# An encoder layer with gathered experts: expert numbers copied four groups at a time, and the first steps of the second attention placed between the last six gather groups of tile 0

### What does this kernel compute?

```python
def chunk(xc):
    q = (xc @ w_query).reshape(TOK_CHUNK, PEER_HEADS, 2, PEER_HALF)
    s1 = jnp.einsum('thd,hkd->thk', q[:, :, 0], sub_keys_1, preferred_element_type=jnp.float32)
    s2 = jnp.einsum('thd,hkd->thk', q[:, :, 1], sub_keys_2, preferred_element_type=jnp.float32)
    v1, i1 = lax.top_k(s1, PEER_TOPK)
    v2, i2 = lax.top_k(s2, PEER_TOPK)
    ...
    g = jax.nn.softmax(vals, axis=-1)
    u = jnp.take(expert_u, experts, axis=0)
    vv = jnp.take(expert_v, experts, axis=0)
    a = jax.nn.gelu(jnp.einsum('td,thkd->thk', xc, u, preferred_element_type=jnp.float32), approximate=False) * g
    return jnp.einsum('thk,thkd->td', a.astype(vv.dtype), vv, preferred_element_type=jnp.float32)
```

### What does the change do?

It does three things.

- POOL: `numbers` copies the numbers of four groups at once (128x16) into one of two sides of `now` and waits for this copy; `gather_u` and `gather_v` no longer copy, and wait for the last of the four rows of a half buffer only.
- End of sequence 0's routing: PE, ACT and DVE take the first steps of the second attention (three projections, the transposes of the values, the first scores, the modulation of the input) between groups 26 to 31 of tile 0, not after them. DVE does its part of group 26 before the normalising.
- Start of the second routing on ACT: the places of the first two groups (26 and 27 of tile 3) stand ahead of the emptying of the query banks.

```diff
+            def numbers(tile, quad, side):
+
+                pool.tensor_copy(now[:, side, :, :].rearrange("p r k -> p (r k)"),
+                                 experts[:, tile % 2, ds(4 * GS * quad, 4 * GS)]).then_inc(now_set, 1)
+                pool.wait_ge(now_set, tile * (GPT // 4) + quad + 1)
+
+            def gather_u(tile, quad, r, side):
+
+                h, turn = r % 2, 2 * quad + (tile * GPT + r) // 2
+                pool.wait_ge(u_read[h * GS + GS - 1], turn)
                 fence()
...
-                for k in range(h * GS, (h + 1) * GS):
-                    pool.wait_ge(v_read[k], turn)
+                pool.wait_ge(v_read[h * GS + GS - 1], turn)
                 fence()
...
+                    with pool.Fori(0, GPT // 8 - 1) as i:
+                        for b in range(2):
+                            quad = 2 * i + (b + 1)
+                            first_three(tile, quad, 1 - b)
+                            numbers(tile, quad + 1, b)
+                            gather_u(tile, quad + 1, 0, b)
+                            gather_v(tile, quad, 3, 1 - b)
...
+            def attend_begin(s, rest):
+
                 pe.wait_ge(h_ready, 2 * C * s + C)
...
                 for x in range(3):
                     project_part(x)
+                    rest(1 + x)
                 turn_values()
-                first_scores(0)
+                rest(4)
+                pe.wait_ge(PA.emptied, used[PA].n)
+                pe.wait_ge(PV.emptied, used[PV].n)
+                scores(0, 0)
+                rest(5)
+
+            def attend(s):
+                scores(1, 0)
...
                 if s + 1 < SEQS:
                     squares_sum(s + 1, 0)
-                hook.rest()
+                    hook.rest_back(GPT - OVER)
+                    attend_begin(s + 1, lambda k: hook.rest_back(GPT - OVER + k))
+                    hook.own.end(hook.tile)
...
+            def attend_begin(rest):
+                rest(0)
+                empty(PA, backwards(qkv[0][0]), src=by_tile(PA), scale=DH ** -0.5)
+                rest(1)
+                empty(PV, qkv[0][1])
+                rest(2)
+                empty(PA, valueT)
+                rest(3)
+                empty(VB, qkv[0][2])
+                rest(4)
...
                 beside_route = RouteHooks(beside, routed, s)
+                beside_route.front(0, 0, 0)
+                beside_route.back(0, 0, 0)
+                beside_route.front(0, 0, 1)
                 empty(PA, qhalf[0])
                 empty(XA, qhalf[1])
...
+                    def rest(k):
+
+                        beside_route.rest_back(GPT - OVER + k)
+                        beside_route.rest_front(GPT - OVER + k + 1)
+
+                    beside_route.rest_front(GPT - OVER)
                     act.wait_ge(x_in, 16 * (s + 2))
                     norm_root(s + 1, 0, oaT)
-                beside_route.rest()
+                    attend_begin(rest)
+                    beside_route.rest_back(GPT - 1)
+                    beside_route.own.end(beside_route.tile)
...
+                    beside_route.rest_front(GPT - OVER)
                     dve.wait_ge(x_in, 16 * (s + 2))
                     normalise(oaT, oaT)
-                for j in range(2):
-                    dve.wait_ge(stage_out[j], 16 * NT * (s + 1))
-                beside_route.rest()
+                    modulate(s + 1, 0, oaT)
+                    for n in range(GPT - OVER + 1, GPT):
+                        beside_route.rest_front(n)
+                    beside_route.own.end(beside_route.tile)
```

More of the change, by code:

```diff
@@ L232, in rest, with rest_front, rest_back @@
         for n in range(GPT - OVER, GPT):
-            self.own.front(0, n, self.tile)
-            self.own.back(0, n, self.tile)
+            self.rest_front(n)
+            self.rest_back(n)
         self.own.end(self.tile)
+    def rest_front(self, n):
+        self.own.front(0, n, self.tile)
+    def rest_back(self, n):
+        self.own.back(0, n, self.tile)
 UNITS = (2 * NT, 2, 2)
@@ L717, in _ @@
                 pool.wait_ge(listed, HEADS * s + 1)
[L718 to L721, removed]
+                numbers(tile, 0, 0)
+                gather_u(tile, 0, 0, 0)
+                first_three(tile, 0, 0)
                 pool.wait_ge(listed, HEADS * s + 2)
-                gather_u(tile, 0, 4)
+                numbers(tile, 1, 1)
+                gather_u(tile, 1, 0, 1)
@@ L740, in _ @@
-                gather_v(tile, HEADS - 1, 3)
+                gather_v(tile, 0, 3, 0)
+                with pool.Fori(0, HEADS // 2 - 1) as i:
+                    for b in range(2):
+                        head = 2 * i + (b + 1)
+                        first_three(tile, head, 1 - b)
+                        pool.wait_ge(listed, head + (HEADS * s + 2))
+                        numbers(tile, head + 1, b)
+                        gather_u(tile, head + 1, 0, b)
+                        gather_v(tile, head, 3, 1 - b)
@@ L742, in _ @@
+                gather_u(tile, HEADS - 1, 1, 1)
+                gather_v(tile, HEADS - 1, 0, 1)
+                gather_u(tile, HEADS - 1, 2, 1)
+                gather_v(tile, HEADS - 1, 1, 1)
+                for j in range(2):
+                    pool.wait_ge(record_out[j], 16 * HEADS * (s + 1))
+                tile_loads(tile + 1)
+                gather_u(tile, HEADS - 1, 3, 1)
+                gather_v(tile, HEADS - 1, 2, 1)
+                gather_v(tile, HEADS - 1, 3, 1)
                 for tile in range(NT * s + 1, NT * (s + 1)):
@@ new lines, in project_part, with turn_values @@
+            def project_part(x):
+                bank = (PA, PV, PA)[x]
+                chunk_landed(x)
+                pe.wait_ge(bank.emptied, used[bank].n)
+                product(bank, lambda c: w[:, x, c * P:(c + 1) * P], lambda c: hT[:, c, :], C, first=True)
+            def turn_values():
+                pe.wait_ge(PA.emptied, used[PA].n)
+                pe.wait_ge(VB.emptied, used[VB].n)
+                for tile in range(NT):
+                    mm = pe.transpose(VB[:, tile * P:(tile + 1) * P], valueT[:, tile * P:(tile + 1) * P],
+                                      ident[:, :])
+                mm.then_inc(VB.filled, 1)
+                used[VB].up()
@@ new lines, in scores @@
+            def scores(tile, j):
+                q, k, v = qkv[j]
+                for x in range(2):
+                    pe.wait_ge(S[x].emptied, used[S[x]].n)
+                    rows = slice(x * DH, (x + 1) * DH)
+                    pe.matmul(S[x][:, :], q[rows, tile * P:(tile + 1) * P], k[rows, :],
+                              start=True, stop=True).then_inc(S[x].filled, 1)
+                    used[S[x]].up()
+            def attend_begin(s, rest):
+                pe.wait_ge(h_ready, 2 * C * s + C)
```

101 lines of the change are left out of this document (30 added, 71 removed).

### What did one profiled run look like?

How to read it: one execution, slowest core, us unless ns; L and a number is a source line. 1 busy time by engine, 2 the same in 40 slices (tenths; PEclk the granted TensorE clock), 3 DMA queues, 4 the chain that set the end, 5 groups by cost and what they waited for, 6 DMA issues and landing times.

```text
span 4701.6 us, 38570 instructions
## 1 busy us (share of the span) xinstructions
PE 3635.2 (77%) x9534; PEld 1681.4 (36%) x9534; DVE 2652.8 (56%) x6318; ACT 1086.7 (23%) x2432; POOL 2665.7 (57%) x2853
## 2 busy tenths in 40 slices
PE   8999997987887878787772896468866776776676
PEld 2444554433343334344341342234322222222222
DVE  1232113004887599997878768698854344444433
ACT  1344322001212254533331111012111111111111
POOL 0000000001887577778887767468777777777776
PEclk9999997998998888888785898689989888888888
DMA  7121221223999899999998888789999999999998
GB/s 265 58 65 51 67 63 29 78 71 142 357 345 324 295 337 327 335 345 339 348 338 286 327 329 313 259 296 353 335 334 357 334 350 336 334 343 345 339 333 299
DMA packets 475435, 1267.39 MB, mean 270 GB/s; under 512 B 56664, under 2 KB 186104, under 8 KB 472992
## 3 DMA queue, kind: packets, MB, share of 16 engines
q0 software_dynamic: 297888, 1084.10, 63.3%
q1 hardware_dynamic: 175680, 176.51, 12.0%
q10 hardware_dynamic: 1728, 5.24, 0.3%
HBM read 1250.85 MB, written 14.84 MB: 269 GB/s over the span
## 4 chain that ended last, share of the span: by engine, by line
POOL 31%; PE 28%; issue 19%; DVE 15%; DMA 4%; ACT 2%; POOLq 1%; SPq 0%; DVEq 0%; ACTq 0%
POOL vrows L700 16%; POOL urows L688 11%; PE bank_pa L781 7%; PE bank_pv L781 7%; DVE vsum L1491 5%; DVE urows L1450 3%; PE bank_xa L781 3%; POOL pad_p L667 2%; PE bank_xv L781 2%; POOL experts_now L681 2%; PE bank_o L803 1%; PE bank_xv L803 1%; DMA vrows<-in_expert_v,experts_now 1%; DMA urows<-in_expert_u,experts_now 1%; PE bank_s L853 1%
## 5 line engine op out<-in xcount | busy, mean ns | idle before, releaser
L1450 DVE CUSTOM_DVE_ANT_0 urows<-urows,h_tile 128x1024 f32<-128x1024 f32 x1024 | 1236.7, 1226 | 809.3 <-DMA urows<-in_expert_u,experts_now 781.3
L700 POOL DMA_INDIRECT vrows<-in_expert_v,experts_now x1024 | 1203.7, 1175 | 273.4 <-issue 238.1
L688 POOL DMA_INDIRECT urows<-in_expert_u,experts_now x1024 | 1112.1, 1086 | 307.1 <-issue 304.3
L781 PE MATMUL bank_pa<-hT,w 128*128 128x512 f32 x1792 | 835.2, 621 | 80.3 <-DMA w<-in_w_heads 39.9
L803 PE MATMUL bank_s<-vrows,vdiag 128*128 128x512 f32 x1024 | 555.5, 705 | 234.4 <-DMA vrows<-in_expert_v,experts_now 212.2
L716 POOL DMA_DIRECT2D h_tile<-h_tiles x2 | 1.3, 652 | 1113.6 <-DMA h_tiles<-region 1113.6
L803 PE MATMUL bank_o<-vrows,vdiag 128*128 128x512 f32 x768 | 450.7, 672 | 198.4 <-DMA vrows<-in_expert_v,experts_now 157.3
L781 PEld LDWEIGHTS bank_pa<-hT,w 128*128 128x128 f32 x1792 | 351.0, 200 | 532.9 <-issue 474.3
L1164 ACT ACTIVATE vdiag<-ident,weights 128x128 f32<-128x128 f32 x640 | 214.1, 392 | 1393.6 <-DVE weights L1468 1212.9
L1491 DVE SCALAR_TENSOR_TENSOR vsum<-vrows,weights,vsum 128x1024 f32<-128x1024 f32 x384 | 493.8, 1286 | 39.1 <-DMA vrows<-in_expert_v,experts_now 28.6
L803 PEld LDWEIGHTS bank_s<-vrows,vdiag 128*128 128x128 f32 x1024 | 226.1, 227 | 563.7 <-issue 450.9
(11 more groups left out here) (264 smaller groups left out, 3784.6 us busy)
## 6 DMA issues: line engine op xcount, KB each, us to landing
w<-in_w_heads SPq DMA_DIRECT2D x120, 512.0 KB, 6.7
w<-in_w_merge SPq DMA_DIRECT2D x48, 512.0 KB, 3.7
w<-in_w_query SPq DMA_DIRECT2D x32, 576.0 KB, 7.3
urows<-in_expert_u,experts_now POOLq DMA_INDIRECT x1024, 6.1
vrows<-in_expert_v,experts_now POOLq DMA_INDIRECT x1024, 6.3
urows<-in_w_ada SPq DMA_DIRECT2D x8, 1536.0 KB, 7.7
vrows<-in_w_ada SPq DMA_DIRECT2D x8, 1536.0 KB, 7.4
w<-in_w_out SPq DMA_DIRECT2D x16, 512.0 KB, 6.0
```

Source lines behind the costliest of these rows:

```text
L688: pool.indirect_dma_start(out=urows[:, h * GS + k, :], out_offset=None, in_=ins["expert_u"], in_offset=bass.IndirectOffsetOnAxis(ap=now[:, ...
L700: pool.indirect_dma_start(out=vrows[:, h * GS + k, :], out_offset=None, in_=ins["expert_v"], in_offset=bass.IndirectOffsetOnAxis(ap=now[:, ...
L781: mm = pe.matmul(out, lhsT(c), rhs(c), start=(c == 0), stop=(c == n - 1))
L1450: dve.tensor_tensor_reduce(urows[:, j, :], urows[:, j, :], h2_tile[:, b, :], 1.0, 0.0, ALU.mult, ALU.add, dots[:, p, k:k + 1]).then_inc(u_ ...
```

### What were the times without the change?

| | |
|---|---|
| three runs, median (lowest to highest) | 4699.75 us (4692.89 to 4710.6) |
| profiled execution, its own time | 4703.92 us |
| its span, first to last instruction | 4701.6 us |
| busy: PE, DVE, ACT, POOL | 77%, 56%, 23%, 57% |
| DMA, read and written | 1267.39 MB, mean 270 GB/s |
| of this by POOL's queue | 1084.10 MB |
| mean granted TensorE clock | 0.878 |

### What was expected?

POOL's own instruction row was taken to set the pace in the last three tiles, transfers some 5% behind. Gains 66 + 14 + 7 = 87 from 4703.9 gave 4617, as a median 4613, stated as 4615; range 4555 to 4685.

### Faster or slower?

Faster: a run takes 2.6% less time than it did.

The changed kernel takes **4574.62 us** at the median of four runs (4562.36 to 4584.37) against 4696.32 us for the kernel before (4692.4 to 4710.6): a ratio of 0.9739, 95% interval 0.9718 to 0.976, 122 us less. The forecast was 4615 with a range from 4555 to 4685. The sign and the range hold; the gain was forecast at 85 us and is 122. The profiled execution took 4584.37 us, its span 4582.1.

The account below looks back on a forecast made before the run.

Parts of the forecast that it names:

- first rival: While tiles are gathered: the transfers bind after all, the copy and wait savings give only 10 to 40 us; chance 0.20.
- A: POOL's gathers: one copy for four groups and one wait for four rows gain 66 us, bounds 0 and 109.
- I take 0.40: Last three tiles: gain of 0.40 us a group in 96 groups from fewer copies and waits, 38 us.
- lower bound: Last three tiles: only 0.22 us of copy and 0.31 of pause are sure, 0.40 us a group.
- 0.25 a group: Stretch 2000 to 2500 us, 36 groups: gain of 0.25 us a group, since weights share the queues, 9 us.
- upper bound: POOL's groups: 0.78 us in three groups of four, 0.59 us a group; 109 us over 184 groups.
- The room that the transfers leave: Gathered tiles: 363 against 340 to 348 GB/s leaves 4 to 6%, or 0.5 to 0.8 us a group.
- A at its upper bound: Rival for POOL's copies and waits: they gain 109 us, giving 4570 us in all; chance 0.06.
- cost nothing that I can find: POOL's half buffers: the three waits dropped from each give no gain, being passed while previous issues run.
- B: End of tile 0: second attention's first steps between the last six groups gain 14 us, bounds 6 and 23.
- C: Start of second routing: ACT's activations for tile 3's groups 26 and 27 ahead of query evictions gain 7 us, bounds 0 and 7.5.
- slower rival: Second attention and its merge: gathers filling the queues make 92 weight loads late, 4733 us; chance 0.05.

Follow-up runs that it names:

- A alone: The kernel before with only POOL's part of the change (one copy for four groups, one wait for a half buffer): 4585.99 us, ratio 0.9756.
- e7: The change with the fence ahead of each U half written twice: 4602.37 us, ratio 0.981 to the kernel before.
- e9: The change with one fence for a U half and the V half behind it, in tiles 1 to 3 and 5 to 7 only: 4561.48 us, ratio 0.972.
- e6: The change with each group copying its own four numbers again, still one wait for a half buffer: 4651.52 us, ratio 0.9915.
- e2: The change with POOL's part taken back (old copies and four waits), the PE, DVE and ACT parts kept: 4673.93 us, ratio 0.9942.
- e5: The change with the waits on all four rows of a half buffer back, copies four groups wide: 4586.07 us, ratio 0.9763.
- without B: The change with the second attention's first steps after tile 0's last sums again: 4580.18 us, ratio 0.9747.
- e8: The change with one fence for a U half and the V half behind it, both waits ahead of the U half: 4604.84 us, ratio 0.981.

### Why was the prediction right, and where its sizes were not?

The table sets the forecast's terms, summed by place, against the profiled executions, in us of gain over the first trace of before (in the rows' order, the second trace of before differs from it by -4, +6, -1 and +1):

| from, to | forecast | A alone | change, two executions |
|---|---|---|---|
| first gather, first maximum | 9 + 14 | 13 | 24, 26 |
| first maximum, second routing | 9 + 7 | 37 | 33, 39 |
| second routing, tile 4's store | 9 | 13 | 10, 10 |
| tile 4's store, tile 7's store | 38 | 58 | 54, 54 |

**What bounds the kernel: right.** POOL's own row paced the last three tiles and still does: less in it made them quicker, more in it (e7) slower. The first rival, that the transfers bind, is refuted by e7 and by the 379 GB/s of e9. Nor did full queues make the issuing itself slow: in tiles 5 to 7 of the change each of the 154 gathers (of 767) that took over 1.09 us on POOL ran beside a dot product of DVE.

**A, the term that was mis-sized: 66 us forecast, 115 measured.** Three things went into it.

- *Tiles 5 to 7, "I take 0.40".* Over the two executions of before and the two of the change, a tile went from 397.4 to 380.1 us (tile 7 up to its last V gather), 0.54 us a group. By kind of instruction: copies -11.2 us a tile, fences +5.2, pauses under 0.6 us -8.3, U gathers +1.4, V gathers -3.1, waits for readers -1.3. The forecast's two pieces come out near their size: copies less the fences' stretching are 6.0 (forecast 24 x 0.22 = 5.3), pauses 8.3 (24 x 0.31 = 7.4). The second is in part luck: 0.31 us was one pause, their mean was 0.22, and the pauses behind copies gave only 5.4 us; another 3.7 came between the fences and the U gathers behind them, which were in no term. The gathers and waits, another 3 us a tile, were in none either. So the lower bound was nearly the right size for the two parts, but not for the whole.
- *Tile 2, 0.25 a group "since weights share the queues".* This is the step that failed. Tile 2 gained 24 us between the two pairs of executions (444.6 to 420.2), 0.76 us a group, over the upper bound. Copies gave 10.8 and pauses 5.3 there, and the fences did not grow, they fell by 2.8. Counted over what each instruction takes with nothing beside it (0.945 us a gather, 0.18 a fence, 0.20 a copy), POOL's instructions took 99 us more in tile 2 before and 84.5 in the change (each the mean of two traces), so 14.5 us of the stops went away; in tiles 5 to 7 they took 48.5 and 45.5 us more a tile, so nearly all of the stops were handed on. The discount had no row behind it: weights are loaded beside the gathers there, but e9 moved 379 GB/s in this tile.
- *"The room that the transfers leave, 363 against 340 to 348 GB/s ... enough for 0.40, not for much more".* The best 100 us of the old trace were read as a ceiling. They were none: e9 reaches 379 GB/s over 402 us, and the old trace itself had 379 in the 35 us from 1555. With this gone, the chance of 0.06 for A at its upper bound was too low: A came out at 115 (106 to 123), about that bound.

The Trainium skill (SBUF — State Buffer, Who interferes with whom) says that a DVE instruction with two SBUF inputs and a GpSimd instruction that reads SBUF exclude each other. Tiles 5 to 7 agree with it: the long gathers all had a dot product beside them, and the fences took 5.2 us more where the copies gave 11.2. What the prediction drew from it, that the stretched part is handed to the next reader everywhere and A is then 74 at most, does not hold: in tile 2 the fences handed nothing back, and A gave 115. Why the stopping there shrank with the row, and not in tiles 5 to 7, no run here settles.

**The dropped waits "cost nothing that I can find": wrong with a copy in front.** Behind a copy the mean pause is 0.22 us with them and 0.12 without; with a copy in each group the medians make it some 13 us (e6 against e2), an amount at the edge of what the two intervals tell. With four groups to a copy it is some 1 us a tile in the trace (e5).

**B: the mechanism as forecast, the size a little under, and 3 to 11 us of it left at the second routing.** The first maximum comes 10.9 us behind the end of the sums (10.8 worked out, 11.5 taken). The sums end 12 us later than without B (427.7 against 415.4 us behind the first gather; forecast 9). That leaves 11 of the 14. POOL's later gathers for these sums were costed at nothing, "inside this". They are not: 18 us more of standing for PE than without B, in the tile where A alone had gained 17.

**C: as forecast.** DVE's stand went from 21.7 to 14.5 us, 7.2, and what is late next is the scores. In the median it can't be told from 0.

**The sum.** A 115 alone and B with C 27 alone stand against 122 for all: beside A, B and C add some 8 us, less than the intervals of the two ratios. The forecast added its terms. The some 20 us by which the parts overlap, of which 6 are seen in tiles 0 and 1 and the others are not explained, hid part of the larger error in A: 142 us would have put the time at 4558, just inside the range, which is luck and not the forecast's sum. The slower rival did not come: PE's waits for weights behind the first maximum, up to the second routing, fell from 39.9 to 20.5 us on its costliest bank.

### What carries over to other kernels?

When an engine that issues gathers never waits for buffers, price its row by every instruction and pause in it, stage by stage, and don't discount a stage for shared queues without a row that shows them full. The best rate seen in an old trace can be what the pacing engine allowed there, and no ceiling of the transfers, as here. Gains of neighbouring stages need not add: moving work between the last groups of a tile can make the gathering engine stand there, so look at who waits at the border once both are in.

### What did the runs show that was not expected?

- A small POOL instruction between two gathers is nearly free where no dot product stops it. POOL's timeline in tile 5, first of the change, from the last U gather of a half over the fence to the first V gather, then of e9 without that fence:

```profile
3565.60 0.94 POOL L696 DMA_INDIRECT urows<-in_expert_u,experts_now  x1 [0.30 <-issue]
3566.56 0.18 POOL L673 TENSOR_TENSOR pad_p<-zeros 1x1 f32<-1x1 f32 x1
3566.90 2.00 POOL L707 DMA_INDIRECT vrows<-in_expert_v,experts_now  x1
```

```profile
3564.48 0.94 POOL L699 DMA_INDIRECT urows<-in_expert_u,experts_now  x1 [0.30 <-issue]
3565.73 0.94 POOL L711 DMA_INDIRECT vrows<-in_expert_v,experts_now  x1 [0.30 <-issue]
```

  From the start of the U gather to that of the V gather it is 1.30 us with the fence and 1.25 without: the fence stands in the 0.30 us by which two gathers are apart anyway. That fits e8's last tiles, which gained nothing. The second fence of e7 had no such pause to stand in, and cost 0.20 us.
- In tile 2 the same removal came with V gathers of 1024 ns at the mean and not 1189, and the stops of POOL there, counted as in the part on A, fell from 84.5 to 65 us, while in tiles 5 to 7 it gave nothing. Why the two differ is open.
- Semaphore waits behind a wait for a copy have a price: a mean pause of 0.22 us with four of them, 0.12 with one.
